# Encoder block in split precision on eight cores: order of the V weights, of the first x blocks, of the residual and of one query turn

## What was changed

`v_pair` makes two V blocks together, weight piece by weight piece: it stands for blocks 0 and 1 and for blocks 6 and 7. The halves of the first two x blocks are scaled by ScalarE straight into the high part, in four instructions of 128x128 for each half, and VectorE makes scaling and difference in one instruction each; GpSimd scales from block 2 on. The constants table is loaded in two parts, the gain columns first and everything else from a step behind the first splits. The step `x_norm` of block i+3 becomes that of block i+2. `diag`, `rows`, both `flog` steps and the first part of the forget gate stand ahead of the last V pair. The first feed-forward piece goes between the two turns of the residual row, and the memory queries are turned before the probabilities of unit 8. Dummy matmuls: 20 and 14 in place of 18 and 8.

```diff
--- before.py
+++ after.py
@@ -56,7 +56,7 @@
 REFILL_LAG = 1
 MERGE_LAG, FFN_LAG = 2, 2
 EARLY_UNITS = 6
-WARM_UP = (18, 8)
+WARM_UP = (20, 14)
 
 POOL_PIECES = (29, 32, 35)
 ACC = 3
@@ -66,6 +66,8 @@
 GAINS = ("g_mix_post", "g_ffn_pre", "g_ffn_post")
 
 SMALL = dict(ident=(0, 128), rope=(128, 384), sel=(384, 392), g_pre=(392, 400), g_mem=(400, 408))
+
+FACTORS, MATRICES = slice(392, 408), slice(0, 392)
 
 SMALL_EARLY = dict(tri=(0, 128), band=(128, 384), w_flog=(384, 448))
 
@@ -155,52 +157,56 @@
 
 
 
-        self.add("x_scale", 0, 0)
-        self.add("x_scale", 0, 1)
-        self.add("x", 0, 0)
+        self.add("x_first", 0, 0)
         self.add("split", self.next_piece())
-        self.add("x", 0, 1)
-        for w in range(3):
+        self.add("x_first", 1, 0)
+        self.add("split", self.next_piece())
+        for i in range(2):
+            self.add("x_first", i, 1)
+        for w in range(2):
             self.add("split", self.next_piece())
-        for i, part in ((1, 0), (1, 1), (2, 0)):
-            self.add("x_scale", i, part)
-        for i in (1, 2):
-            self.add("x", i, 0)
-            if i == 1:
-                self.add("x", i, 1)
-            self.add("x_norm", i - 1)
-            self.add("x_root", i - 1)
+        self.add("constants")
+        self.add("x_scale", 2, 0)
+        self.add("x", 2, 0)
+        for i in range(2):
+            self.add("x_norm", i)
+            self.add("x_root", i)
         self.add("x_scale", 3, 0)
-        self.add("x_norm", 2)
-        self.add("x_root", 2)
-        for i in range(NB):
+        for i in range(0, NB - 2):
             if i + 4 < NB:
                 self.add("x_scale", i + 4, 0)
-            if i == NB - 3:
-                self.add("diag")
-            g = self.group()
-            self.add("v", i, g)
-            self.add("v_keep", i, g)
+            if i == 0:
+                pair = [self.group(), self.group()]
+                self.add("v_pair", 0, *pair)
+            if i >= 2:
+                g = self.group()
+                self.add("v", i, g)
+            self.add("v_keep", i, pair[i] if i < 2 else g)
             if i + 3 < NB:
                 self.add("x", i + 3, 0)
-                self.add("x_norm", i + 3)
-                self.add("x_root", i + 3)
-            if i == NB - 3:
-                for w in range(4, SPLIT_SLOTS):
-                    self.add("split", w)
-                self.rows_of = [self.group(), self.group()]
-                for h in range(2):
-                    self.add("rows", h, self.rows_of[h])
-            if i == NB - 1:
-                for w in range(4):
-                    self.refill(w, lag=0)
-            if i >= NB - 2:
-                h, g = i - (NB - 2), self.group()
-                self.add("flog", h, g)
-                self.add("flog_keep", h, g)
+            if i + 2 < NB:
+                self.add("x_norm", i + 2)
+                self.add("x_root", i + 2)
+        for w in range(4, SPLIT_SLOTS):
+            self.add("split", w)
+        self.add("diag")
+        self.rows_of = [self.group(), self.group()]
+        for h in range(2):
+            self.add("rows", h, self.rows_of[h])
+        for h in range(2):
+            g = self.group()
+            self.add("flog", h, g)
+            self.add("flog_keep", h, g)
+        self.add("forget")
+        pair = [self.group(), self.group()]
+        self.add("v_pair", NB - 2, *pair)
+        for w in range(4):
+            self.refill(w, lag=0)
+        for i in range(2):
+            self.add("v_keep", NB - 2 + i, pair[i])
+        self.add("forget_bias")
         for piece in self.pieces_of("own", "fq", 4, lambda g, w: [("q_keep", "fq", g, w)]):
             self.put(piece)
-        self.add("forget")
 
         for b in range(4):
             w = self.next_piece()
@@ -287,12 +293,16 @@
         self.add("residual", ga, gb)
         for h in range(2):
             self.add("x1", h)
-            self.turn(f"x1_{h}")
+        self.turn("x1_0")
+        self.fill(lag=2)
+
+        keep_hidden = lambda j: lambda g, w: [("hidden", j, g, w)]
+        first, *others = self.pieces_of("ffn_in", ("ffn_in", 0), 4, keep_hidden(0))
+        self.put(first, lag=None)
+        self.turn("x1_1")
         self.fill(lag=0)
         self.add("x1_square")
-
-        keep_hidden = lambda j: lambda g, w: [("hidden", j, g, w)]
-        self.put_all(self.pieces_of("ffn_in", ("ffn_in", 0), 4, keep_hidden(0)))
+        self.put_all(others)
         for j in range(NJ):
             if j + 1 < NJ:
 
@@ -341,14 +351,13 @@
         self.outputs(u - 2)
         if u == 9:
             self.add("fox_read")
+            self.turn("mq")
         if u:
             self.unit_turns(u - 1)
         for n, piece in enumerate(pieces):
             if n == 0 and u > 0:
                 softmax()
             self.put(piece, lag=REFILL_LAG if u >= EARLY_UNITS or n < len(pieces) - 1 else None)
-            if (u, n) == (9, 1):
-                self.turn("mq")
             if n == 0 and u == 0:
                 softmax()
             if (u, n) == (10, 1):
...
@@ -592,7 +602,7 @@
 
         if i >= 2:
             return [(i + 3, slice(0, KD))]
-        return [(2 * i + 1 + part, slice(KD // 2 * part, KD // 2 * (part + 1))) for part in range(2)]
+        return [(2 * part + 1 + i, slice(KD // 2 * part, KD // 2 * (part + 1))) for part in range(2)]
 
     def by_pool(w):
 
...
@@ -749,11 +759,7 @@
             act.dma_start(gate_bias[:, n % 2, :], d["b_branch"][0:1, HALF * n:HALF * (n + 1)].to_broadcast([P, HALF]))\
                 .then_inc(bias_loaded[n % 2], 16)
 
-        act.dma_start(small[:], d["small"]).then_inc(small_loaded, 16)
-        act.dma_start(small_early[:], d["small_early"]).then_inc(early_loaded, 16)
-        act.dma_start(key_rows[:], d["key_rows"]).then_inc(rows_loaded, 16)
-        act.dma_start(f_bias[:], d["b_fgate"]).then_inc(rows_loaded, 16)
-        act.dma_start(sink[:], d["sinks"][0:1, :].to_broadcast([P, HEADS])).then_inc(sinks_loaded, 16)
+        act.dma_start(small[:, FACTORS], d["small"][:, FACTORS]).then_inc(factors_loaded, 16)
 
         for kind, *a in steps:
             if kind == "split":
@@ -762,10 +768,25 @@
                 if w >= SPLIT_SLOTS:
                     act.wait_ge(*used(w - SPLIT_SLOTS))
                 copy(hi(w), slot_of(("w", w)), w_hi_ready)
+            elif kind == "x_first":
+                i, part_of = a
+                n, ks = x_parts(i)[part_of]
+                act.wait_ge(factors_loaded, 16)
+                act.wait_ge(x_loaded[n - 1], 16)
+                for k in range(ks.start, ks.stop):
+                    last = act.activation(xg[:, block_of(i), 0, k, :], x_raw(i, k), ACT.Identity,
+                                          scale=const("g_pre")[:, k:k + 1])
+                last.then_inc(x_hi_done, 1)
+            elif kind == "constants":
+                act.dma_start(small[:, MATRICES], d["small"][:, MATRICES]).then_inc(small_loaded, 16)
+                act.dma_start(small_early[:], d["small_early"]).then_inc(early_loaded, 16)
+                act.dma_start(key_rows[:], d["key_rows"]).then_inc(rows_loaded, 16)
+                act.dma_start(f_bias[:], d["b_fgate"]).then_inc(rows_loaded, 16)
+                act.dma_start(sink[:], d["sinks"][0:1, :].to_broadcast([P, HEADS])).then_inc(sinks_loaded, 16)
             elif kind == "x":
                 i, part_of = a
                 n, ks = x_parts(i)[part_of]
-                act.wait_ge(x_scaled, n)
+                act.wait_ge(x_scaled, n - 4)
                 copy(xg[:, block_of(i), 0, ks, :], x_raw(i, ks), x_hi_done)
             elif kind == "x_norm":
                 i, = a
@@ -807,6 +828,7 @@
                 act.activation(f_low[:], f_low[:], ACT.Exp, scale=-1.0).then_inc(gate_act, 1)
                 act.wait_ge(gate_act, 3)
                 act.activation(f_low[:], f_low[:], ACT.Ln, bias=1.0).then_inc(gate_act, 1)
+            elif kind == "forget_bias":
                 act.wait_ge(gate_dve, 3)
                 act.wait_ge(bias_cleared, 1)
                 copy(key_bias[0:HEADS, :], f_z[:], bias_hi_done)
@@ -982,8 +1004,6 @@
         dve.memset(f32(key_bias[:]), 0.0).then_inc(bias_cleared, 1)
 
         dve.memset(f32(fq_lo[:]), 0.0)
-        dve.wait_ge(small_loaded, 16)
-
         for kind, *a in steps:
             if kind == "split":
                 w, = a
@@ -1003,6 +1023,16 @@
                         wf[:, :, 0:HEADS], wf_ready)
                     dve.wait_ge(sinks_loaded, 16)
                     dve.tensor_scalar(sink_raw[:], sink[:], 1.0 / SCALE["swa"], None, ALU.mult).then_inc(sink_ready, 1)
+            elif kind == "x_first":
+                i, part_of = a
+                n, ks = x_parts(i)[part_of]
+                m = block_of(i)
+                dve.wait_ge(x_hi_done, n)
+                for k in range(ks.start, ks.stop):
+                    last = dve.scalar_tensor_tensor(out=xg[:, m, 1, k, :], in0=x_raw(i, k),
```

(43 more changed lines are left out.)

## The computation

```python
    for l in range(DEPTH):
        h = rmsnorm(x, g_mix_pre[l])
        z = h @ w_in[l]
        (fq, fk, fv, flog, sq, sk, sv, mq, glog) = jnp.split(z, split_idx, axis=-1)

        logf = jax.nn.log_sigmoid((flog + b_fgate[l]).astype(jnp.float32))
        y_fox = fox_attention(fq.reshape(b, s, FOX_HEADS, HEAD_DIM),
                              fk.reshape(b, s, FOX_HEADS, HEAD_DIM),
                              fv.reshape(b, s, FOX_HEADS, HEAD_DIM), logf) @ w_o_fox[l]

        q_s = rope(sq.reshape(b, s, SWA_HEADS, HEAD_DIM), pos)
        k_s = rope(sk.reshape(b, s, SWA_KV_HEADS, HEAD_DIM), pos)
        v_s = sv.reshape(b, s, SWA_KV_HEADS, HEAD_DIM)
        y_swa = swa_sink_attention(q_s, k_s, v_s, sinks[l]) @ w_o_swa[l]

        mem_n = rmsnorm(mem, g_mem[l])
        y_mem = memory_cross_attention(mq.reshape(b, s, MEM_HEADS, MEM_HEAD_DIM), mem_n,
                                       w_mem_kv[l]) @ w_o_mem[l]

        gates = jax.nn.sigmoid(glog + b_branch[l]).reshape(b, s, N_BRANCH, D_MODEL)
        merged = gates[:, :, 0] * y_fox + gates[:, :, 1] * y_swa + gates[:, :, 2] * y_mem
        x = x + rmsnorm(merged @ w_out[l], g_mix_post[l])

        h = rmsnorm(x, g_ffn_pre[l])
        a, c = jnp.split(h @ w_ffn_in[l], 2, axis=-1)
        x = x + rmsnorm((jax.nn.silu(a) * c) @ w_ffn_out[l], g_ffn_post[l])
    return x
```

## The kernel as it stood

| | before |
|---|---|
| device time, median of 3 runs | 394.19 us (390.65 to 395.44) |
| profiled execution, its own time | 391.46 us |
| span of the slowest core in it | 389.6 us |
| busy PE / DVE / ACT / POOL | 363.7 / 301.3 / 257.4 / 54.9 us |
| mean granted TensorE clock, core 4 | 0.984 |
| mean HBM traffic | 227 GB/s over the span |
| ScalarE copy of 128x1024 (L744) | 1055 ns |
| VectorE difference of 128x1024 (L973) | 1263 ns |
| ScalarE copy of V, 128x512 (L746) | 0.69 us |

### One profiled run, no edit

How to read it: one execution, slowest core, us unless ns; L and a number is a source line. 1 busy time by engine, 2 the same in 40 slices (tenths; PEclk the granted TensorE clock), 3 DMA queues, 4 the chain that set the end, 5 groups by cost and what they waited for, 6 DMA issues and landing times.

```text
span 389.6 us, 4847 instructions; the slowest of 8 cores (387.8 to 389.6 us)
## 1 busy us (share of the span) xinstructions
PE 363.7 (93%) x1734; PEld 292.9 (75%) x1734; DVE 301.3 (77%) x357; ACT 257.4 (66%) x364; POOL 54.9 (14%) x57
## 2 busy tenths in 40 slices
PE   6899999999998889999989999988779999999993
PEld 6688778888888679988867788766658888888872
DVE  3667524756777877877799999799869998899892
ACT  2587424746545767768866998576668767777771
POOL 2489200000050440000223000000210000000001
PEclk9899999999999989999999999999989999999998
DMA  8999510930341785356459999999999999999921
GB/s 229 334 322 334 181 56 0 294 85 0 108 163 54 216 274 186 136 177 223 140 144 336 176 270 294 290 338 341 331 309 323 339 332 336 299 337 342 324 100 54
DMA packets 25544, 88.91 MB, mean 228 GB/s; under 512 B 2984, under 2 KB 3240, under 8 KB 25512
## 3 DMA queue, kind: packets, MB, share of 16 engines
q1 hardware_dynamic: 23616, 84.42, 67.6%
q10 hardware_dynamic: 1904, 4.18, 4.1%
HBM read 88.06 MB, written 0.52 MB: 227 GB/s over the span
## 4 chain that ended last, share of the span: by engine, by line
PE 43%; DVE 29%; DMA 12%; ACT 8%; issue 6%; ACTq 0%; SPq 0%; DVEq 0%; POOLq 0%; POOL 0%
DVE w_lo L973 12%; DMA raw<-in_weights 8%; DMA raw_keys<-in_weights 5%; PE acc L1426 5%; PE acc L1432 5%; PE acc L387 5%; PE acc L389 5%; PE acc L388 5%; PE acc L1429 5%; PE turn_ps L1498 2%; DVE fk L1049 2%; ACT fk L829 2%; ACT w_hi L744 2%; PE wide L1408 2%; PE wide L1414 2%
## 5 line engine op out<-in xcount | busy, mean ns | idle before, releaser
L973 DVE TENSOR_TENSOR w_lo<-raw,w_hi 128x1024 fp32r<-128x1024 f32 x54 | 67.3, 1263 | 13.8 <-ACT w_hi L744 13.4
L973 DVE TENSOR_TENSOR w_lo<-raw_keys,w_hi 128x1024 fp32r<-128x1024 f32 x49 | 60.3, 1251 | 4.2 <-ACT w_hi L744 3.5
L744 ACT ACTIVATE w_hi<-raw 128x1024 fp32r<-128x1024 f32 x56 | 57.6, 1055 | 5.7 <-DMA raw<-in_weights 5.3
L744 ACT ACTIVATE w_hi<-raw_keys 128x1024 fp32r<-128x1024 f32 x50 | 51.6, 1055 | 3.0 <-DMA raw_keys<-in_weights 2.4
L387 PE MATMUL acc<-w_hi,xg 128*128 128x512 f32 (+1 forms) x80 | 30.8, 385 | 4.2 <-DVE w_lo L973 4.2
L389 PE MATMUL acc<-w_hi,xg 128*128 128x512 f32 (+1 forms) x80 | 30.5, 381 | 0.0
L388 PE MATMUL acc<-w_lo,xg 128*128 128x512 f32 (+1 forms) x80 | 30.4, 380 | 0.0
L973 DVE TENSOR_TENSOR w_lo<-raw_heads,w_hi 128x1024 fp32r<-128x1024 f32 x24 | 28.2, 1219 | 1.6 <-ACT w_hi L744 1.1
L1426 PE MATMUL acc<-w_hi,hT_hi 128*128 128x512 f32 x88 | 29.2, 413 | 0.0
L1432 PE MATMUL acc<-w_lo,hT_hi 128*128 128x512 f32 x88 | 28.1, 401 | 0.0
L1254 POOL TENSOR_SCALAR stat<-stat 128x1 f32<-128x1 f32 x3 | 2.9, 979 | 168.3 <-ACT merged L967 90.1
(11 more groups left out here) (229 smaller groups left out, 851.0 us busy)
## 6 DMA issues: line engine op xcount, KB each, us to landing
raw<-in_weights SPq DMA_DIRECT2D x56, 512.0 KB, 7.1
raw_keys<-in_weights SPq DMA_DIRECT2D x50, 512.0 KB, 18.6
raw_heads<-in_weights SPq DMA_DIRECT2D x24, 512.0 KB, 19.2
raw_tail<-in_weights SPq DMA_DIRECT2D x10, 512.0 KB, 19.1
raw<-in_x_rows SPq DMA_DIRECT2D x8, 512.0 KB, 12.9
x_in<-in_x_blocks SPq DMA_DIRECT2D x6, 512.0 KB, 12.4
gate_bias<-in_b_branch ACTq DMA_DIRECT2D x6, 256.0 KB, 11.1
x_in<-in_x_blocks SPq DMA_DIRECT2D x4, 256.0 KB, 9.0
```

The lines of the kernel that those rows point to most:

```text
L744: act.activation(out, in_, ACT.Copy).then_inc(signal, 1)
L973: dve.tensor_tensor(out, whole, f32(high), ALU.subtract).then_inc(signal, 1)
```

## Forecast, written ahead of the run

TensorE was taken to set the pace, with loads limiting the later gain. The sum, +1 and +1.5 us at the start and -1 to -2 later, was called about no change; forecast 393.5 us, range 388.5 to 398.0.

## Measured

Change in run time: +0.56%.

The changed kernel took 395.72 us (median of 20 runs, from 394.07), the kernel before 394.19 us. The ratio is 1.0056, 95% interval 1.0033 to 1.0078: about 2.2 us slower. Timed again in a later set of runs, it was 395.1 against 394.3 us, ratio 1.0021 (0.9985 to 1.0058), so the loss is small, between nothing and 0.8%. The profiled execution took 396.19 us. That of the kernel before took 391.46 us, 2.7 us under its median, so the two traces differ by more than the kernels do.

What follows compares the result with a forecast made beforehand.

Steps and rivals of the forecast that it cites:

- The wait that the prediction feared: At `rows`, TensorE idles about 5.4 us for the last square and `diag`, now behind V of block 5.
- V of block 5 ending near 43 us: In the V stage, a sooner first weight piece and a better clock end this block near 43, before 47.2 us.
- a clock that stays up: At the start, a shorter gap before the first V matmul brings back another 1 to 2 us of clock.
- the loss at K: From `rows` on, `rows` starts 1 us later, near 48.4 us, and 1 to 2 us may go to a lowered clock.
- the booked 4 us: Ahead of `rows`, V of block 5 ends near 43 in place of 47.2 us; most is lost at `rows`.
- the residual row: At its second turn, a feed-forward piece fills 2 us at most of a 2.89 us wait; perhaps half reaches the end.
- the sooner query turn: In the attention, turning the memory queries sooner opens the last load slots earlier and may give 0.5 to 1 us.

## Looking back

### Why the prediction was wrong

The forecast was 393.5 us, a shade faster; it was 395.72 us, a shade slower, within the range given. The wait that the prediction feared did come as described, but the rest of its sum was mis-sized, and the forecast didn't follow the sum: 2.5 us lost at the start and 1 to 2 us gained later is 0.5 to 1.5 us slower, and 393.5 us is 0.7 us faster.

- **Main cause: a wait of 5.0 us at `rows`, and the low clock behind it.** `rows` are the matmuls that spread the row scales over the partitions, and `diag` is VectorE's step that feeds them. The change puts the square of the last row block behind the V copy of block 5 on ScalarE, and `diag` behind the split of weight piece 4 on VectorE. Each engine goes through its list in order, so both started only when V of block 5 was done, and TensorE, which has `rows` next, idled. The prediction had 5.4 us; the trace has 4.95 to 4.96 us on every core. (The terms that the prediction listed add up to 6.0 us. GpSimd's root of about 1 us ran beside the split's copy, and without it they give 5.0 us.) Behind the idle stretch the granted clock was 0.59 and then 0.71 on the core that ended last, where it was 1.00 before; from `rows` to K it took 28.1 us in place of 26.2 us in the median core. With the square and `diag` moved back ahead of V of block 5 and nothing else altered, the wait was 0.2 us, the clock 1.00, and the kernel took 0.976 (0.967 to 0.985) of the time before, from two runs, where the changed kernel took 1.0056. With the query turn moved back too, and timed together with the changed kernel, it was 389 against 395 us. So without the wait the change gains some 5 us (with the query turn back) to 10 us, and with it the change loses 2 us.
- The Trainium skill, "PSUM — Partial Sum Buffer", section "Engine vs sequencer instructions", says that the queues of ScalarE, VectorE and GpSimd are strict FIFO. The trace agrees: the square stood right behind the V copy at 47.89 us and started at 48.47 us; with the two steps swapped it ran at 44.69 us, ahead of it.
- The Trainium skill, "TensorE: Matmul & The Clock Gate", section "Part 1: The HAM clock gate (the "warmup" mystery)", says that the clock has two levels, 1.2 GHz when idle and 2.4 GHz when busy. By the rows, the 5 us of idling were followed by four matmuls in 3.75 us in place of 1.88 us, which is that factor of two.
- **Wrong step: V of block 5 ending near 43 us.** The first weight piece did come sooner, and the first V matmul started 2.7 us sooner in the median (2.5 forecast). But 1 to 2 us more were booked for a clock that stays up. The clock did stay up: over 12 to 44 us it was 1.00 on six of the eight cores and 0.95 on two, where it had been 0.89 to 0.96. The time that this was to give back never came. On the slowest core V of block 5 ended at 47.8 us, where it was 47.4 us before. From the first V matmul to `rows` it took 36.3 us in the median, both before and with the wait taken away: what the better clock gave went in part into new waits within V, 0.9 us in the median core and none before. On the slowest core these were 0.7 us at most at a time for weight pieces and 1.9 us for an x block. That x block is in these rows of the changed kernel, and the last row is the same difference before:

```profile
24.66 1.90 POOL L1307 TENSOR_TENSOR x_in<-x_in,small 128x1024 f32<-128x1024 f32 x1
...
27.57 1.90 POOL L1307 TENSOR_TENSOR x_in<-x_in,small 128x1024 f32<-128x1024 f32 x1 [1.01 <-DMA x_in<-in_x_blocks]
27.69 2.86 DVE L995 TENSOR_TENSOR xg<-x_in,xg 128x1024 fp32r<-128x1024 f32 x1 [2.54 <-ACT xg L754]
```

```profile
26.74 2.73 DVE L973 TENSOR_TENSOR xg<-x_in,xg 128x1024 fp32r<-128x1024 f32 x1 [0.66 <-ACT xg L744]
```

  GpSimd scales block 3 at 24.66 us in place of 23.72 us, and VectorE's difference is done 1.1 us later than before, while TensorE wanted it sooner. The difference, 1.23 us otherwise, took 2.86 us while GpSimd scaled the next block, but it took 2.73 us before too, so this is no new loss. The Trainium skill, "SBUF — State Buffer", section "Terms", calls the port pair of VectorE and GpSimd an exclusive lock that is held for a whole instruction; the trace agrees, as the difference ended 1.1 us after GpSimd's instruction did, in both kernels.
- **Mis-sized: the loss at K.** The sum had +1 us at `rows` and up to +2 us of clock; it was +2.5 us and +1.9 us, 4.4 us in all. The first of these is the step above: the gain ahead of the wait was 2.7 us in place of the booked 4 us. A further 1.0 us within K goes with the new order: TensorE waits 0.8 us to turn the queries, as ScalarE's copy of them now stands behind one for the forget gate that waited 6.0 us for VectorE.
- **Left out: a gain of 1.6 us in the attention.** With the old start TensorE waited 3.0 to 3.3 us for the first probabilities, with the new one 1.6 us, on every core. With the parts at the start alone, K was 3.8 us late and the dummies 2.4 us.
- **Mis-sized: the residual row.** It was booked with 2 us at most, of which the loads would take half. The part alone gave 0.9864 (0.9786 to 0.9941) of the time before, and held against the same kernel without it 2.9 us; in the traces, from the dummies to the end took 102.0 us in place of 104.6 us. A load share of 1.00 in the feed-forward part didn't mean that TensorE waited for loads: from 320 to 350 us it was busy for 30.00 us both before and after the change.
- **Not borne out: the sooner query turn.** It was booked as a gain of 0.5 to 1 us by opening load slots sooner. Instead the next but one turn waited 3.5 us for the bank, with a granted clock of 0.50 behind it, and the stretch from the first scores to the last outputs took 108.4 us, with the turn back in its place 105.7 us. From the first scores to the feed-forward part it took 156.7 and 156.1 us in two executions, with the turn back 154.4 us, so some 2 us of this are left there. Whether it reaches the end isn't settled: putting it back gave 0.9956 against 1.0021 in one pair and 0.9863 against 0.976 in the other, each pair from two sets of runs.
- **Beside this, one core was read for all.** The forecast took its start from the slowest core by span, whose first V matmul came at 11.57 us. The others began at 12.0 to 14.3 us, and `rows` stood at 49.8 us in the median, not at 47.2 us. What this did to the forecast isn't shown.

The errors partly cancel: too little loss at the start, too little gain at the residual row and in the attention. That the time still came out near the forecast and within the range is in part luck.

### What to carry to other kernels

When a step is moved in a list that several engines walk in order, follow everything that the next step of the busiest engine waits for, on each engine, to the instruction that now stands ahead of it: here two steps worth 3 us of small work (the last square and `diag`) cost 5 us of idling and 2 us of clock. Move the consumer only together with its producers. Price a shift at the start on the median core beside the one that ended last (K came 4.4 us late on the first and 7.8 us on the second), and check that the figure forecast is the sum of its terms. Count matmuls in a window beside the busy time, since a lowered clock doesn't show in the latter.

### What the runs showed of the hardware

- VectorE's difference of 128x1024 took 2.86 and 2.74 us when it started 0.1 and 0.2 us behind a GpSimd instruction on a tensor of the same size, and 1.23 us alone. Both ended 1.1 us after GpSimd's instruction.
- Splitting the scaling of an x half into four ScalarE instructions of 128x128 cost 1.28 us, where one copy of 128x512 took 0.63 us; four differences took 1.14 us, where one took 0.69 us. (The four instructions scale as well, with a factor for each partition.)
- The first weight piece was there at 7.27 us in place of 9.11 us, but over the first 6 us the loads moved 124 GB/s in place of 182 GB/s, for a reason that isn't shown. First the changed kernel, then the one before:

```profile
0.00:6.00 6.00, 4.96 (x23) 4.96 (x24) 2.90 (x4) 2.18 (x5) 0.28 (x5) 1.00 0.58 124
6.00:10.00 4.00, 2.63 (x21) 2.39 (x21) 2.36 (x5) 2.46 (x7) 0.00 (x0) 1.00 1.02 230
```

```profile
0.00:6.00 6.00, 4.96 (x26) 4.96 (x27) 2.90 (x4) 1.28 (x1) 0.67 (x6) 1.00 0.67 182
```
